# Expert weights stored so that each partition reads one 8 KB run per chunk

**Profiler page.** One profiled execution on the slowest core, in us unless ns is written; L12 is line 12 of the kernel. 1 busy time (PEld: TensorE's weight loads), 2 busy tenths in 40 slices (PEclk: granted clock), 3 DMA queues, 4 the chain that ended last, 5 costly groups with the idle time before them and its releaser, 6 DMA issues. The chain is left out here.

```text
span 2339.4 us, 27222 instructions
## 1 busy us (share of the span) xinstructions
PE 2041.7 (87%) x10928; PEld 814.8 (35%) x10928; DVE 705.7 (30%) x1519; ACT 341.2 (15%) x778; POOL 119.0 (5%) x131
## 2 busy tenths in 40 slices
PE   3999768984999999999999799996788599888888
PEld 1556555341222222222222244444554133222222
DVE  3004456045221311222212333207952422111112
ACT  2002333010000000000000222204531000000000
POOL 0001000111000000000000000003301000000000
PEclk6999877996999999999999999999999799999999
DMA  8520501845779788797797500101022699999998
GB/s 327 227 108 1 180 1 54 325 157 193 259 270 304 256 291 288 251 313 268 258 316 258 208 2 7 72 0 35 22 101 99 249 408 409 409 409 409 409 409 323
DMA packets 136094, 519.59 MB, mean 222 GB/s; under 512 B 13256, under 2 KB 16072, under 8 KB 132960
## 3 DMA queue, kind: packets, MB, share of 16 engines
q1 hardware_dynamic: 132496, 507.61, 58.8%
q0 software_dynamic: 3536, 11.14, 1.5%
HBM read 511.28 MB, written 7.44 MB: 222 GB/s over the span
## 5 line engine op out<-in xcount | busy, mean ns | idle before, releaser
L1248 PE MATMUL ps<-ring,arena 128*64 128x512 f32 x3072 | 772.6, 611 | 55.2 <-ACT arena L1346 18.5
L1248 PEld LDWEIGHTS ps<-ring,arena 128*64 128x64 f32 x3072 | 176.8, 136 | 469.1 <-issue 348.0
L1253 PE MATMUL ps<-ring,arena 128*32 128x256 f32 x3072 | 245.8, 392 | 0.0
L1473 PE MATMUL ps<-ring,arena 128*128 128x512 f32 x512 | 225.2, 596 | 1.4 <-PEq L336 1.4
L1363 DVE TENSOR_TENSOR resid<-resid,ps 128x512 f32<-128x512 f32 x180 | 123.7, 688 | 294.1 <-PE ps L1275 294.1
L1275 PE MATMUL ps<-arena 128*128 128x512 f32 (+1 forms) x360 | 177.9, 617 | 4.1 <-issue 3.4
L1253 PEld LDWEIGHTS ps<-ring,arena 128*32 128x32 f32 x3072 | 60.4, 108 | 313.0 <-issue 313.0
L1406 DVE SCALAR_TENSOR_TENSOR arena<-ps,arena 64x512 f32<-64x512 f32 x64 | 48.0, 750 | 354.3 <-PE ps L1253 207.8
L1007 PE MATMUL ps<-ring,arena 128*128 128x512 f32 x320 | 141.8, 601 | 1.2 <-PEq L763 1.2
L1473 PEld LDWEIGHTS ps<-ring,arena 128*128 128x128 f32 x512 | 96.4, 192 | 115.2 <-issue 115.2
L1341 ACT ACTIVATE arena<-ps 128x512 f32<-128x512 f32 x32 | 19.1, 597 | 669.3 <-PE ps L1253 405.3
(11 more groups left out here) (147 smaller groups left out, 1542.4 us busy)
## 6 DMA issues: line engine op xcount, KB each, us to landing
ring<-in_exp_w_gate SPq DMA_DIRECT2D x128, 1024.0 KB, 5.1
ring<-in_exp_w_up SPq DMA_DIRECT2D x128, 1024.0 KB, 7.9
ring<-in_exp_w_down SPq DMA_DIRECT2D x128, 1024.0 KB, 9.7
ring<-in_ada_w SPq DMA_DIRECT2D x8, 3072.0 KB, 10.4
ring<-in_ada_w SPq DMA_DIRECT2D x8, 2048.0 KB, 7.3
ring<-in_od_w_in SPq DMA_DIRECT2D x12, 1024.0 KB, 7.2
arena<-mods SPq DMA_DIRECT2D x20, 512.0 KB, 7.2
ring<-in_ada_w SPq DMA_DIRECT2D x8, 1024.0 KB, 11.7
```

The source lines that it names most:

```text
L1248: last = nc.tensor.matmul(bank(bx, 0, (1, 512), p=64 * half, n=64), lx, view(ring, w0 + half * 512, (1, 512)), start=(k == 0), stop=(k == ...
L1253: last = nc.tensor.matmul(bank(bc, cc, (1, 256), p=32 * q, n=32), lc, view(ring, w0 + q * 256, (1, 256)), start=(k == 0), stop=(k == KT - 1))
L1473: last = nc.tensor.matmul(bank(j % 4), view(arena, HT_AT + k * W1 + hT_cols(cb, t), (1, P)), view(ring, cb * 4 * SLOT + k * 512, (1, 512)) ...
```

**Timings so far.**

- median of 3 runs: 2348.19 us (2344.71 to 2349.31)
- span of the profiled execution: 2339.4 us
- TensorE matmul busy: 2041.7 us, 87%
- VectorE busy: 705.7 us, 30%
- ScalarE busy: 341.2 us, 15%
- main DMA queue: 132496 packets, 507.61 MB, 58.8% of 16 engines
- loads of each expert matrix: 128 of 1024 KB each

**Task.**

```python
def expert_choice_ffn(h, w_router, w_gate, w_up, w_down):   # each w: (16, 1024, 1024)
    bsz, n, _ = h.shape
    cap = EC_CAPACITY_FACTOR * n // N_EXPERTS               # 64 latent, 32 context tokens
    aff = jax.nn.softmax(jnp.einsum('bnd,de->bne', h, w_router).astype(jnp.float32), axis=-1)
    gate, idx = lax.top_k(jnp.swapaxes(aff, 1, 2), cap)
    b_idx = jnp.arange(bsz)[:, None, None]
    xs = h[b_idx, idx]
    a = jnp.einsum('becd,edf->becf', xs, w_gate)
    u = jnp.einsum('becd,edf->becf', xs, w_up)
    y = jnp.einsum('becf,efd->becd', jax.nn.silu(a) * u, w_down) * gate[..., None].astype(h.dtype)
    return jnp.zeros_like(h).at[b_idx, idx].add(y)
```

**Patch.** The host stores each expert matrix in another order, outside the timed program: in each 1 MB chunk the two rows that go to one partition now lie side by side. A partition's part of a chunk is then one run of 8 KB in DRAM, not two of 4 KB that lie 512 KB apart. The load's two access patterns are written to match. The contents of SBUF, the number and size of the loads and their order stay.

```diff
         def expert_src(layer, e, ch):
             w = (exp_w_gate, exp_w_up, exp_w_down)[ch // 4]
-            r0 = (ch % 4) * 2 * P
             if isinstance(e, int):
-                return w[layer, e, r0:r0 + 2 * P, :].rearrange("(k p) n -> p k n", p=P)
-            return w[layer, bass.ds(e, 1), r0:r0 + 2 * P, :].rearrange("e (k p) n -> p (e k) n", p=P)
+                return w[layer, e, ch % 4]
+            return w[layer, bass.ds(e, 1), ch % 4].rearrange("e p n -> p (e n)")

         def ring_chunk(ch):
-            return view(ring, ch * 2 * SLOT, (SLOT, 2), (1, SLOT))
+            return view(ring, ch * 2 * SLOT, (1, 2 * SLOT))
...
     a["c"] = a["c"].reshape(D)
+
+    for name in ("exp_w_gate", "exp_w_up", "exp_w_down"):
+        w = a[name].reshape(LAYERS, EXPERTS, 4, 2, P, SLOT).transpose(0, 1, 2, 4, 3, 5)
+        a[name] = np.ascontiguousarray(w).reshape(LAYERS, EXPERTS, 4, P, 2 * SLOT)
```

**Forecast.** Weight transport by the full DMA engines was taken to bound the second mixture: 461 us at 409 GB/s becomes 443 at 426, 18 to 19 us less, with 1 us taken back at its start, giving 2330 us, range 2323 to 2341.

**Effect.** Faster: a run takes 0.59% less time than it did.

The changed kernel took 2335.0 us (median of 5 runs, 2330.32 to 2337.0) against 2349.25 us (median of 5 runs, 2344.71 to 2349.31): 14.25 us less, ratio 0.9941, 95% interval 0.9924 to 0.9957. That is faster, by 0.6%, where 2330 us was forecast.

A forecast was written before the change was run, and what follows sets the result against it.

The forecast's parts named there:

- only the second mixture would gain: Both layers' mixtures: first has TensorE busy 670 of 700 us, gains nothing; second has DMA engines full at 409 GB/s.
- TensorE's own need: Second mixture: two experts need 54.2 us of TensorE work against 62.8 us through weight loads; about 60.2 us after the change.
- given back at its start: Start of the second mixture: TensorE frees chunks slower than they can be fetched, so 1 us of the saving is lost.
- The rate of 8 KB runs: Second mixture's weight loads: 426 GB/s as for ada_w, against 409; 188.7 MB in 443 us, not 461, 18 to 19 us less.
- The strongest way to the other side: Second mixture: contiguous 1 MB reads load memory unevenly, about 400 GB/s, 10 us more, 2358 us; chance of slower 0.04.

**Why the prediction was right, and 4 us too bold.**

**The cause.** The kernel became 14.25 us faster because each run of contiguous bytes costs the DMA engines about 9 ns beside its bytes, and the second mixture waits for the DMA engines. With 2, 4 and 8 KB per run that stage moved 387, 409 and 421 GB/s. On 16 engines that is 2048 x 16 / 387 = 84.7 ns, 4096 x 16 / 409 = 160.2 ns and 8192 x 16 / 421 = 311.3 ns per run: 75.5 ns more for 2 KB more and 151.1 ns more for 4 KB more, one straight line, 75.5 ns per 2 KB plus 9.2 ns per run. (The rates include the token gathers, 2% of the bytes.) The change saves one such 9.2 ns in every 8 KB. The new DRAM order by itself does nothing: with it, but with the runs cut back to 4 KB in SBUF, the kernel took 2348.18 us, ratio 0.9995 to the kernel before; with 8 KB runs spread 32 KB apart it took 2334.42 us, as the change itself with 2335.0.

The Trainium skill has figures near two points of this line. "DMA: Bandwidth & Descriptors", section "iDMA fabric — 4 AXI ports for 8 engines, asymmetric across TPBs", gives 408.7 GB/s for a lone stream of 1 MiB loads in 4 KiB rows; the traces agree, 409. Its section "Where 436 GB/s comes from" puts the ceiling at 435 GB/s, and the slope measured here without the fixed part, 2048 x 16 / 75.5, is 434. The section "Why small descriptors are slow (HBM only)" of the same page puts the fixed part at about 3 cycles of the DMA engine's bus, on which 4 KB take 128; from 4 to 8 KB that would give 1.2% (an estimate from that page), and the runs gave 421 / 409, 2.9%, so here the measurement decides.

**That only the second mixture would gain: right.** The prediction read TensorE busy 670 of 700 us in the first mixture and expected nothing there. After the change those 670.22 us are the same, and even runs of 2 KB, which made the whole kernel take 2379.07 us, left it at 670.23. The slack is wide: at 253 GB/s the stage asks for far less than any of the three rates.

**That TensorE's own need lies far enough below: right.** The prediction set 54.2 us of TensorE work for two experts against 62.8 us of loading. After the change a pair takes 61.05 us, still the loads' time, and the DMA engines stay full, share 1.01. Of the 192.6 MB of the stage (188.7 of weights and 15 gathers of 0.26) the rates make 470.9 - 457.5 = 13.4 us, and the stage, from its first gather to the end, became 13.1 us shorter, 503.7 to 490.6. So nearly nothing was given back at its start, as forecast.

**The rate of 8 KB runs: the term that was mis-sized.** The prediction took 426 GB/s from the first stage, where the weight ada_w comes in 8 KB runs, got 18 to 19 us for 188.7 MB, took back 1 us for the start of the stage, and so came to 2330 us; of some 18 us less 14.25 came. In the second mixture 8 KB runs reached 421, which makes the saving 5 us smaller; the gathers, left out of the forecast's bytes, add 0.3 us. In the changed kernel the first stage still runs faster than that, 410 to 437, mean 424, in the twelve full slices of 1.5 us after the first three:

```profile
GB/s 0 71 246 415 421 421 431 421 437 437 426 426 421 410 421 404 374 401 418 410 376 269 403 410 304 3 197 273 369 358 414 427 416 420 427 283 0 0 0 0
```

Two explanations were tried. The contiguous megabyte is not it, since runs 32 KB apart gave the same 421. The gathers are worth 1 GB/s at most: between them the rate is 422, and it is the same 422 when they are cut to an eighth (which made the kernel take 2330.89 us). A third one would be TensorE at work beside the loads, and the changed kernel's trace speaks against it. Three stretches of the expert weights' own loads, from its trace (start:end length; busy time and instructions of TensorE, its weight loads, VectorE, ScalarE and GpSimd; clock, DMA share, GB/s):

```profile
1816.00:1827.00 11.00, 0.60 (x4) 0.28 (x4) 9.05 (x22) 0.26 (x1) 0.00 (x0) 0.66 1.01 427
1884.00:1894.00 10.00, 10.00 (x50) 3.30 (x48) 0.86 (x3) 0.60 (x1) 0.00 (x0) 1.00 1.02 428
1892.00:1950.00 58.00, 56.22 (x244) 18.63 (x239) 11.08 (x18) 4.65 (x7) 1.89 (x2) 1.00 1.01 421
```

The same weights came at 427 GB/s with TensorE almost idle and at 428 with TensorE busy 10.00 of 10 us, soon after the DMA engines had become full (the kernel with the runs spread apart shows 427 with TensorE busy 10.00 of 10 us, 1886 to 1896 us); from then on, to the end of the stage, the rate is 421. So the forecast's rate was that of a short full stretch, and it did not carry over to a long one, by 5 GB/s or 1.2%. What lowers the rate after the first 10 us or so is not shown.

**The strongest way to the other side did not come.** Reading 8 KB runs out of one contiguous megabyte was feared to load the memory unevenly and cost 10 us, 2358 us in all. Contiguous and spread runs differ by 0.6 us of 2335, within the scatter.

**What to carry to other kernels.**

Where a stage waits for the DMA engines (their share is 1.0 and the compute engine's own pace, read where its buffers were still full, is faster), count the contiguous runs and not only the bytes: here each cost 9 ns, so 2 KB runs lose 8% to 8 KB runs and 4 KB runs 3%, and a layout that the host prepares once gets that back. Both sides count: a run is cut by a step in SBUF as well as by one in DRAM. Take the rate for the sum from a long full stretch, if the stage is long: rates read over 10 to 20 us after the engines became full were 1% too high here, 5 us of a forecast gain of 18.

**What was not expected of the hardware.**

In the long stage the fixed cost is one number: a line through two rates forecast the third, 387 GB/s and 66.4 us per pair for 2 KB runs, within the 1 GB/s to which the rates are read. In short full stretches it is not. Just before the second mixture the weights came at 389, 410 and 427 GB/s with 2, 4 and 8 KB runs (1822 to 1834, 1814 to 1822 and 1816 to 1827 us of their traces). That is 84.2, 159.8 and 307.0 ns per run, 75.6 ns for the first 2 KB more but only 147.2 for the next 4 KB. So 9 ns is the figure of the long stage, where only the 8 KB runs are slower than in the short stretch by more than 2 GB/s; why only they are is open.

The distance between the runs of one transfer, 0 or 24 KB of gap, does not show in the rate of the long stage, 421 GB/s in both.
